# Identity products on TensorE at three hand-overs between the stages of a decoder trunk

## Chip, cores and metric

The kernel runs on one core of one Trainium2 chip. Times are device microseconds (us) of one execution; of several executions the median is given. A core has five engines with instruction streams of their own: TensorE (PE; its weight loads, which overlap the products, are listed as PEld), VectorE (DVE), ScalarE (ACT), GpSimd (POOL) and SyncE (SP), which issues the transfers. They wait for each other through semaphores. TensorE's clock is granted at one of two levels, 1.2 or 2.4 GHz; the profile lists it as a share of the higher.

## What is computed

Two layers on 256 tokens of 1024 channels, all in float32. Cut to the order of the steps:

```python
h = x
mix = s5_mixer(rmsnorm(h, g0), ...)          # state space mixer, ends in z = g @ w_glu; val * sigmoid(gate)
h = h + rmsnorm(mix, g1)                     # hand-over 1
h = h + rmsnorm(dense_swiglu(rmsnorm(h, g2), w1, w3, w2), g3)     # hand-over 2 behind it
kb, vb = shared_kv(h, kv_norm, w_kv, positions)
mix = moba_mixer(rmsnorm(h, g0), w_q, w_o, kb, vb, ...)           # attention, ends in o @ w_o
h = h + rmsnorm(mix, g1)                     # hand-over 3
h = h + rmsnorm(moe_swiglu(rmsnorm(h, g2), router, w1, w3, w2), g3)   # top 2 of 8 experts
```

## The kernel before

The 256 tokens lie in two tiles of 128 partitions (`NT` = 2), the 1024 channels in eight blocks of 128 (`KT` = 8). Each engine's program is written out by hand as one stream, and semaphores set the order.

All large products have float32 weights that arrive in pieces of 1 MB through a ring of seven buffers (`raw`). ScalarE makes a rounded copy of each piece (`high`, `make_high`, L509), VectorE the rest (`low`, `make_low`, L939), and TensorE takes each product as three: high times high, high times low, low times high (`mm3`, L1210 to L1212), each with 128 x 512 results. `up_half` runs one piece against two tiles of tokens: 24 such products. Eight PSUM banks of 512 float32 columns take the results.

The stages stand in TensorE's stream in this order: the state space mixer and its GLU (products with `s5_w_glu`, into banks 0 to 7), the dense feed forward (`dense`, results in banks 4 to 7), K and V, Q, attention, the output product (banks 0 to 3), the routing, and the eight experts in a loop.

At a hand-over the stage's result is normed and added to the residual `x`. ScalarE squares the rows and sums them (L486) and takes the root (L493); VectorE takes the reciprocal (L787), multiplies by it and by the gains (L999) and adds to `x` (L1001), one tile of tokens after the other, and raises `added_0`, `added_1` or `added_2` for each. TensorE waits for these in `transposes` (L1291), which turns the eight blocks of each tile, by a matmul in its transpose mode against the identity `ident`, into four banks, first tile first. When the second tile's blocks are in a bank, VectorE multiplies by the norm's gains (`by_channel`, L1008), ScalarE rounds (L525), VectorE makes the rest (L1012), bank after bank; TensorE waits for the first two of the four (`channels_ready`) and starts the next stage. At hand-over 3, into the routing, banks 4 to 7 take the transposes. TensorE waits for all four multiplied banks (`moe_v`) and makes the router's products of 8 columns (L1466). VectorE splits a weight piece (L939), multiplies, makes the normed rows for the experts (L1103, L1107), clears the sums, and then reads the router's result (L1115), chooses the experts and places the tokens; TensorE counts places (L1473 to L1477) and gathers the tokens of the first expert (`gather_half`, L1486).

`glu_out` is raised by VectorE at each of the four products of value and gate of the GLU (L989), two for each half of the channels. Attention's products (L1432 to L1436 the scores, two of which add the mask by a product with the identity) are plain float32 products; each stands as two instructions in the profile.

Of the kernel before, what the change touches and what calls it, by code (L numbers as in the profile page):

```python
# [14 lines left out]
P = 128  # L15
D = 1024
S = 256
NT = S // P
# [104 lines left out]
def trunk(nc, a, out):  # L123

    ctx = ExitStack()
    with ctx:
        def sb(name, shape, dt=F32):
            return ctx.enter_context(nc.sbuf_tensor(name, shape, dt))
# [3 lines left out]
        def sem(name):  # L132
            if name not in sems:
                sems[name] = ctx.enter_context(nc.semaphore(name))
            return sems[name]
# [8 lines left out]
        ident = sb("ident", [P, P])  # L144
# [53 lines left out]
        ps = ctx.enter_context(nc.psum_tensor("ps", [P, 8, BK], F32))  # L198
# [1006 lines left out]
        def _(pe):  # L1205
            mm = nc.tensor.matmul
# [12 lines left out]
            def channels_ready(name):  # L1219
                pe.wait_ge(sem(name), 2)  # L1220
                second_half.append(name)

            def up_half(banks, lhs, n, k, i=0, at=None):

                split_ready(n, i)
                if k == 1 and second_half:
                    pe.wait_ge(sem(second_half.pop()), 4)
                w = split_of(n if at is None else at)
                for b, bank in enumerate(banks):
                    for f in range(4):  # L1230
                        last = mm3(ps[:, bank, :], lhs(b, 4 * k + f), [t[:, f, :] for t in w],
                                   k == 0 and f == 0, k == 1 and f == 3)
                last.then_inc(sem("used"), 1)
# [23 lines left out]
            def dense():  # L1257

                at = {q: FFN0 + c for c, q in enumerate(FFN_ORDER)}
                for j in range(FULL + 2):  # L1260
                    if j <= FULL:
                        if j >= 1:
                            pe.wait_ge(sem("gate_ready"), after(0, j - 1, NT - 1, NT))
                        up_half(range(NT), by_token, at[("w1", j, 0)], 0)
                    if j >= 1:
                        m = width(FFN_ORDER, j - 1, FULL + 1) // P
                        turn_hidden(0, j - 1, NT, m)
                    if j <= FULL:
                        up_half(range(NT), by_token, at[("w1", j, 1)], 1)
                    if j >= 1:  # L1270
                        pe.wait_ge(sem("hidT_ready"), after(0, j - 1, NT - 1, NT))
                        for k in range(m // 2):
                            down_half(at[("w2", j - 1, k)], k, NT, j == 1 and k == 0, j > FULL and k == m // 2 - 1)
                    if j < FULL:
                        for k in range(2):
                            up_half([2 + b for b in range(NT)], by_token, at[("w3", j, k)], k)

            def by_token(b, kt):

                return [t[:, kt, b * P:(b + 1) * P] for t in xT]  # L1280

            def transposes(src, ready, name, bank=0):


                for t in range(NT):
                    if ready:
                        pe.wait_ge(sem(ready), t + 1)
                    for b in range(4):
                        for k in range(2):
                            kt = 2 * b + k  # L1290
                            last = nc.tensor.transpose(ps[:, bank + b, k * S + t * P:k * S + (t + 1) * P],  # L1291
                                                       src[:, t, kt * P:(kt + 1) * P], ident[:])
                        if t == NT - 1:
                            last.then_inc(sem(name), 1)
# [20 lines left out]
            for b in range(NB):  # L1315
                pe.wait_ge(sem("ca_ready"), b + 1)
                for four in range(b * GB, (b + 1) * GB, 4):
# [3 lines left out]
                    for g in range(four, four + 4):  # L1321
                        mm(quarter(0, g)[:, CH:P], bstk[:, g, 0:2 * CH], response(g)[:, 0:P - CH], start=False,
                           stop=False, tile_position=(0, 32 * (g % 4)))
                    for g in range(four, four + 4):
                        last = mm(quarter(0, g)[:, 0:2 * CH], ident[0:2 * CH, 0:2 * CH], dI[0:2 * CH, g, :],
                                  start=False, stop=True, tile_position=(0, 32 * (g % 4)))
# [70 lines left out]
            for n in range(NT):  # L1397
                for c in range(4):
                    up_half([4 * n + 2 * (c // 2) + t for t in range(NT)], by_half, GLU0 + 4 * n + c, c % 2)

            transposes(x, "added_0", "ffn_transposed")
            channels_ready("ffn_xT")
            dense()

            transposes(x, "added_1", "kv_transposed")
            channels_ready("kv_xT")
            for n in range(KV0, Q0):
                c, k = divmod(n - KV0, 2)
                up_half([2 * c + t for t in range(NT)], by_token, n, k)

            pe.wait_ge(sem("k_copied"), 2 * NT)
            transposes(x, None, "q_in_transposed")
            pe.wait_ge(sem("k_turned"), 2 * NT)
            pe.wait_ge(sem("v_copied"), 2 * NT)
# [43 lines left out]
            for n in range(O0, MOE0):  # L1458
                c, k = divmod(n - O0, 2)
                up_half([2 * t + c for t in range(NT)], by_token, n, k)  # L1460

            transposes(x, "added_2", "moe_transposed", 4)
            pe.wait_ge(sem("moe_v"), 4)
            for t in range(NT):
                for kt in range(KT):
                    last = mm(ps[:, 0, t * E:(t + 1) * E], tmpT[:, kt, t * P:(t + 1) * P], wr[:, kt, :],  # L1466
                              start=(kt == 0), stop=(kt == KT - 1))
# [132 lines left out]
```

## Time and profile before

| | |
|---|---|
| three runs | 1726.61, 1723.92, 1727.05 us; median 1726.61 |
| the profiled execution | 1731.92 us, of it 1729.8 from the first to the last instruction (the span) |
| mean granted clock of TensorE | 0.965 |
| busy, share of the span | PE 1585.3 us (92%), PEld 1300.1 (75%), DVE 1215.1 (70%), ACT 972.4 (56%), POOL 12.5 (1%) |
| instructions | 20718, of them 7978 matmuls |

All places in time below are microseconds from the start of the span. A row of the timeline gives start, duration, engine, line, operation, what is written from what, how many instructions are merged, and in brackets how long the engine sat idle before and what ended that. Matmuls are pipelined: the duration of one is longer than the distance to the next, and the pace is read from the starts.

### The profile page before, as it was taken

To read this page: it belongs to the slowest core of one execution; us is meant where nothing else is said; L and a number is where in the kernel's file an instruction comes from. 1 tells how busy PE (TensorE), PEld (TensorE's weight loads), DVE (VectorE), ACT (ScalarE), POOL (GpSimd) and SP (SyncE) were. 2 spreads that over 40 slices of the span, in tenths; PEclk is the share of its full clock that TensorE was granted. 3 is DMA by queue.
4 is the path that set the end of the run, shared out by engine and by line. 5 is a ranking of instruction groups with operands and counts; after the bars stand their busy time and mean duration, and the time that the engine had idled before them with its cause. 6 is when DMAs were issued, how large, how long until landed. Compare 5 with 4: busy or idle time off the path is not lost.

```text
span 1729.8 us, 20718 instructions
## 1 busy us (share of the span) xinstructions
PE 1585.3 (92%) x7978; PEld 1300.1 (75%) x7979; DVE 1215.1 (70%) x963; ACT 972.4 (56%) x781; POOL 12.5 (1%) x52
## 2 busy tenths in 40 slices
PE   1689799979886999998999999999999998999996
PEld 1468688868776888887788788787887886887884
DVE  8974554455545345444887888888888887788885
ACT  5354534444542433434677677676776775676773
POOL 2000000000000000000000000000000000000000
PEclk9989899999895999999999999999999999999998
DMA  4229355544421365554899999999998998899990
GB/s 119 57 80 340 129 176 194 195 158 161 133 73 60 128 192 192 189 186 154 314 372 336 332 373 328 344 371 326 336 379 323 338 379 305 297 369 329 345 379 28
DMA packets 189490, 424.61 MB, mean 245 GB/s; under 512 B 14016, under 2 KB 19264, under 8 KB 189248
## 3 DMA queue, kind: packets, MB, share of 16 engines
q1 hardware_dynamic: 188688, 420.94, 69.1%
q0 software_dynamic: 720, 2.62, 0.4%
q8 instruction: 46, 0.75, 0.2%
q14 instruction: 36, 0.29, 0.0%
HBM read 418.82 MB, written 1.05 MB: 243 GB/s over the span
## 4 chain that ended last, share of the span: by engine, by line
PE 87%; DVE 9%; ACT 2%; issue 2%; POOL 0%; DVEq 0%; ACTq 0%; POOLq 0%
PE ps L1210 26%; PE ps L1212 26%; PE ps L1211 26%; PE ps L1240 2%; PE ps L1486 2%; PE ps L1565 2%; PE ps L1348 1%; DVE s_ca L887 1%; DVE s_ca L885 1%; DVE s_wint L886 1%; DVE xn L999 1%; DVE x L1001 1%; DVE low L939 1%; ACT xn L486 0%; PE ps L1337 0%
## 5 line engine op out<-in xcount | busy, mean ns | idle before, releaser
L939 DVE TENSOR_TENSOR low<-raw,high 128x2048 fp32r<-128x2048 f32 x393 | 897.4, 2291 | 353.3 <-ACT high L509 352.8
L509 ACT ACTIVATE high<-raw 128x2048 fp32r<-128x2048 f32 x393 | 752.2, 1916 | 346.9 <-PE ps L1212 332.8
L1210 PE MATMUL ps<-high,xT_hi 128*128 128x512 f32 x1376 | 547.5, 398 | 28.9 <-issue 18.2
L1212 PE MATMUL ps<-high,xT_lo 128*128 128x512 f32 x1376 | 540.2, 393 | 0.0
L1211 PE MATMUL ps<-low,xT_hi 128*128 128x512 f32 x1376 | 539.7, 392 | 0.0
L1210 PEld LDWEIGHTS ps<-high,xT_hi 128*128 128x128 f32 x1376 | 261.2, 190 | 88.3 <-issue 23.6
L1212 PEld LDWEIGHTS ps<-high,xT_lo 128*128 128x128 f32 x1376 | 260.7, 189 | 55.5
L1211 PEld LDWEIGHTS ps<-low,xT_hi 128*128 128x128 f32 x1376 | 261.3, 190 | 52.7 <-issue 0.2
L1210 PE MATMUL ps<-high,hidT_hi 128*128 128x512 f32 x592 | 232.3, 392 | 2.6 <-DVE hidT_lo L957 2.6
L1212 PE MATMUL ps<-high,hidT_lo 128*128 128x512 f32 x592 | 231.3, 391 | 0.0
L1211 PE MATMUL ps<-low,hidT_hi 128*128 128x512 f32 x592 | 231.3, 391 | 0.0
L541 ACT ACTIVATE hidT_hi<-ps 128x512 fp32r<-128x512 f32 (+1 forms) x75 | 43.0, 592 | 178.1 <-PE ps L1240 178.1
L1210 PEld LDWEIGHTS ps<-high,hidT_hi 128*128 128x128 f32 x592 | 111.8, 189 | 26.3 <-DVE hidT_lo L957 3.0
L1212 PEld LDWEIGHTS ps<-high,hidT_lo 128*128 128x128 f32 x592 | 111.7, 189 | 23.4
L1211 PEld LDWEIGHTS ps<-low,hidT_hi 128*128 128x128 f32 x592 | 111.7, 189 | 22.9
L957 DVE TENSOR_TENSOR hidT_lo<-ps,hidT_hi 128x512 fp32r<-128x512 f32 (+1 forms) x75 | 49.8, 679 | 52.4 <-ACT hidT_hi L541 52.4
L551 ACT ACTIVATE late<-ps 128x512 f32<-128x512 f32 x63 | 37.0, 599 | 40.0 <-PE ps L1212 25.4
L1240 PE MATMUL ps<-ident,late 128*128 128x128 f32 x296 | 42.8, 274 | 5.6 <-DVE late L973 5.6
L973 DVE TENSOR_TENSOR late<-late,ps 128x512 f32<-128x512 f32 x63 | 42.3, 681 | 7.7 <-PE ps L1212 7.7
L1240 PEld LDWEIGHTS ps<-ident,late 128*128 128x128 f32 x296 | 35.4, 140 | 14.0 <-DVE late L973 4.3
L1486 PE MATMUL ps<-onehot,xg_hi 128*128 128x128 f32 x144 | 38.9, 305 | 1.7 <-DVE onehot L1149 1.7
L1486 PE MATMUL ps<-onehot,xg_lo 128*128 128x128 f32 x144 | 39.0, 305 | 0.0
(279 smaller groups left out, 781.4 us busy)
## 6 DMA issues: line engine op xcount, KB each, us to landing
raw<-in_moe_w SPq DMA_DIRECT2D x336, 1024.0 KB, 5.5
raw<-in_ffn_w SPq DMA_DIRECT2D x31, 1024.0 KB, 5.1
raw<-in_s_w_glu SPq DMA_DIRECT2D x8, 1024.0 KB, 10.7
raw<-in_w_kv SPq DMA_DIRECT2D x8, 1024.0 KB, 5.0
raw<-in_w_q SPq DMA_DIRECT2D x4, 1024.0 KB, 5.4
raw<-in_w_o SPq DMA_DIRECT2D x4, 1024.0 KB, 5.1
s_bc<-in_bc SPq DMA_DIRECT2D x1, 2048.0 KB, 11.0
raw<-in_ffn_w SPq DMA_DIRECT2D x4, 512.0 KB, 4.5
```

The costliest lines, as they stand in the source:

```text
L509: nc.scalar.activation(high[:, n % SPLIT, :], raw[:, n % RING, :], ACT.Copy)\
L541: nc.scalar.activation(hidT_hi[:, b, 0:m, :], ps[:, 2 + b, 0:m * P] .rearrange("p (m s) -> p m s", m=m), ACT.Copy)\
L551: nc.scalar.activation(gate_sb[b][:, 0:w], ps[:, b, 0:w], ACT.Silu, scale=rstd[:, b:b + 1] if scaled else 1.0)\
L939: TT(low[:, n % SPLIT, :], raw[:, n % RING, :], high[:, n % SPLIT, :].bitcast(F32), ALU.subtract)\
L957: TT(hidT_lo[:, b, 0:m, :], ps[:, 2 + b, 0:m * P].rearrange("p (m s) -> p m s", m=m), hidT_hi[:, b, 0:m, :].bitcast(F32), ALU.subtract).th ...
L973: ins = TT(hid[b][:, 0:w], gate_sb[b][:, 0:w], up3, ALU.mult)
L1210: mm(out, left[0], right[0], start=first, stop=False)
L1211: mm(out, left[0], right[1], start=False, stop=False)
L1212: return mm(out, left[1], right[0], start=False, stop=last)
L1240: last = nc.tensor.transpose(ps[:, 2 + b, f * P:(f + 1) * P], hid[b][:, f * P:(f + 1) * P], ident[:])
L1486: last = mm(ps[:, 2 * b + half, k * P:(k + 1) * P], xg[part][:, t, kt * P:(kt + 1) * P], onehot[:, t, b * P:(b + 1) * P], start=(t == 0 an ...
L1565: last = mm(ps[:, 4 + q, :], weightedT[:, b, t * P:(t + 1) * P], y_rows[:, b, half * BK:(half + 1) * BK], start=(b == 0), stop=(b == block ...
```

## The change

A helper multiplies the identity by itself, 128 columns in plain float32, into the first 128 columns of a PSUM bank; nobody reads the result. It is called at six places in TensorE's stream: at each of the three hand-overs ahead of the transposes (16, 11 and 11 times) and between the transposes and the wait for the transposed channels (4, 4 and 5 times). In front of the first call TensorE waits for two counts of `glu_out`, after which bank 0 has been read.

```diff
+            def keep_busy(bank, turns):
+
+                for _ in range(turns):
+                    mm(ps[:, bank, 0:P], ident[:], ident[:], start=True, stop=True)
+
             def transposes(src, ready, name, bank=0):
...
+            pe.wait_ge(sem("glu_out"), NT)
+            keep_busy(0, 16)
             transposes(x, "added_0", "ffn_transposed")
+            keep_busy(4, 4)
             channels_ready("ffn_xT")
             dense()
 
+            keep_busy(0, 11)
             transposes(x, "added_1", "kv_transposed")
+            keep_busy(4, 4)
             channels_ready("kv_xT")
...
+            keep_busy(4, 11)
             transposes(x, "added_2", "moe_transposed", 4)
+            keep_busy(0, 5)
             pe.wait_ge(sem("moe_v"), 4)
```

## Rows read from the trace of the kernel before

**Rows 1.** The page's chain that ended last, shares of the span by engine.

```profile
PE 87%; DVE 9%; ACT 2%; issue 2%; POOL 0%; DVEq 0%; ACTq 0%; POOLq 0%
```

**Rows 2.** Timeline of PE around the three hand-overs.

```profile
174.14 0.39 PE L1212 MATMUL ps<-high,xT_lo 128*128 128x512 f32 x1
182.41 1.97 PE L1291 MATMUL ps<-ident,x 128*128 128x128 f32 x8 [7.87 <-DVE x L1001]
184.86 1.97 PE L1291 MATMUL ps<-ident,x 128*128 128x128 f32 x8 [0.49 <-DVE x L1001]
188.99 0.79 PE L1210 MATMUL ps<-high,xT_hi 128*128 128x512 f32 x1 [2.16 <-DVE xT_lo L1012]
...
377.20 0.39 PE L1212 MATMUL ps<-high,hidT_lo 128*128 128x512 f32 x1
382.91 1.97 PE L1291 MATMUL ps<-ident,x 128*128 128x128 f32 x8 [5.32 <-DVE x L1001]
385.36 1.97 PE L1291 MATMUL ps<-ident,x 128*128 128x128 f32 x8 [0.48 <-DVE x L1001]
389.43 0.79 PE L1210 MATMUL ps<-high,xT_hi 128*128 128x512 f32 x1 [2.09 <-DVE xT_lo L1012]
...
523.69 1.97 PE L1291 MATMUL ps<-ident,x 128*128 128x128 f32 x8 [5.32 <-DVE x L1001]
526.15 1.97 PE L1291 MATMUL ps<-ident,x 128*128 128x128 f32 x8 [0.49 <-DVE x L1001]
530.74 7.00 PE L1466 MATMUL ps<-wr,late 128*128 128x8 f32 x32 [2.63 <-DVE late L1008]
```

**Rows 3.** Windows of 1 us: length, five engines' busy time (PE, PEld, DVE, ACT, POOL), PEclk, DMA.

```profile
177.00:178.00 1.00, 0.00 (x0) 0.00 (x0) 0.00 (x0) 1.00 (x2) 0.00 (x0) 0.61 0.93 360
194.00:195.00 1.00, 1.00 (x6) 0.76 (x5) 0.59 (x2) 0.00 (x0) 0.00 (x0) 0.85 0.00 0
382.00:383.00 1.00, 0.09 (x1) 0.09 (x2) 1.00 (x2) 0.11 (x1) 0.00 (x0) 0.51 1.03 371
392.00:393.00 1.00, 1.00 (x5) 0.77 (x5) 0.34 (x1) 0.62 (x1) 0.00 (x0) 0.87 0.00 0
```

**Rows 4.** Timeline of PE: neighbouring products of 512 columns at either clock.

```profile
190.01 0.63 PE L1212 MATMUL ps<-high,xT_lo 128*128 128x512 f32 x1
190.44 0.63 PE L1210 MATMUL ps<-high,xT_hi 128*128 128x512 f32 x1
...
195.45 0.39 PE L1212 MATMUL ps<-high,xT_lo 128*128 128x512 f32 x1
195.68 0.40 PE L1210 MATMUL ps<-high,xT_hi 128*128 128x512 f32 x1
```

**Rows 5.** Timeline of DVE: the GLU's first two sums.

```profile
153.44 1.29 DVE L989 TENSOR_TENSOR mix<-ps,late 128x512 f32<-128x512 f32 x2 [1.77 <-ACT late L641]
```

**Rows 6.** Timeline of PE: float32 products of 128 columns in attention.

```profile
472.27 0.63 PE L1433 MATMUL ps<-mask,ident 128*128 128x128 f32 x2
472.70 0.64 PE L1434 MATMUL ps<-late 128*128 128x128 f32 x2
...
479.52 0.39 PE L1433 MATMUL ps<-mask,ident 128*128 128x128 f32 x2
479.74 0.39 PE L1434 MATMUL ps<-late 128*128 128x128 f32 x2
```

**Rows 7.** A run of transposes alone: timeline of PE, and a window in it.

```profile
75.40 4.24 PE L1348 MATMUL ps<-ident,s_prod 128*128 128x128 f32 x24 [0.72 <-ACT s_sprev L591]
...
78.00:79.00 1.00, 1.00 (x10) 0.95 (x9) 0.86 (x2) 0.66 (x2) 0.00 (x0) 1.00 0.48 96
```

**Rows 8.** Routing: timeline of DVE, and the chain in order (start, us).

```profile
526.01 2.28 DVE L939 TENSOR_TENSOR low<-raw,high 128x2048 fp32r<-128x2048 f32 x1
538.22 0.49 DVE L1115 SCALAR_TENSOR_TENSOR rt<-ps,rstd,rbias 128x8 f32<-128x8 f32 x2
...
545.37 13.90 PE ps L1486 x64
```

## The prediction, made before the change was run

> **What bounds the kernel now.** I read the chain of waits by engine first: TensorE (PE) carries 87% of the chain that ended last [rows 1], so time goes away only where PE's own work gets shorter or where the wait in front of it does. The timelines of the three hand-overs come next [rows 2]. PE ends the GLU at 174.53 (174.14 + 0.39), waits 7.87 us for the first rows of `x`, does 8 transposes, waits 0.49, does 8 more from 184.86, waits 2.16 and starts the dense stage at 188.99. The second hand-over has the same shape: end at 377.59, waits of 5.32 and 2.09, start of the K/V product at 389.43. The third, into routing, has waits of 5.32 and 2.63. In these waits VectorE and ScalarE make the norm and split the transposed rows; the change leaves all of that as it is.
>
> What it can touch is the granted clock. By microsecond [rows 3] it falls within 177 to 178 (0.61 of full speed there, so at about 177.2, 2.7 us after the last GLU product), is back within 194 to 195 (0.85, so at 194.3); falls again at 382.0 (0.51 within 382 to 383), 4.4 us after the last product of the dense stage, and is back at 392.3 (0.87 within 392 to 393). So the dense stage ran its first 5.3 us (188.99 to 194.3) at 1.2 GHz, the K/V product its first 2.8 us. Products of 512 columns start 0.43 us apart there and 0.23 at 2.4 GHz [rows 4]: each us at the low level loses 0.20/0.43 = 0.465 us. That is 2.5 us at the first hand-over and 1.3 at the second: 3.8 us, 0.2% of the run, is about all there is at these two.
>
> **The change part by part.**
>
> The added wait on `glu_out` names two sums that VectorE wrote at 153.44 to 154.73 [rows 5], 20 us before PE comes to it: 0. Behind it on PE stand the turns and then the whole rest of the stream, so if it did hold, all would wait; nothing in the trace lets it hold.
>
> Price of a turn. The trace has no identity times identity, but a product of the same shape and type with the identity as one operand, L1433 (two instructions per product). At the high level the next one starts 0.22 us later, at the low level 0.43 [rows 6]. So 16 turns take 3.5 us high and 6.9 low, against a wait of 7.87; 11 turns take 2.4 or 4.7 against 5.32, twice; 4 turns 0.9 or 1.7 against 2.16 and 2.09; 5 turns 1.1 or 2.2 against 2.63. All fit at either level, with 0.35 to 1 us left at the worst. Cover: the waits themselves. If a turn cost more than 7.87/16 = 0.49 us, the cover at the first hand-over would be gone (rival 3). Below nothing it can't go by itself: the turns make no data anyone waits for, and their banks (0 and 4) are not those that VectorE and ScalarE read meanwhile; what can be gained comes through the clock only.
>
> First group of turns (16, 11, 11). At the high level they end at 178.1 and 380.0, and 4.4 and 2.9 us of idle time are left before the transposes. The clock fell 2.7 and 4.4 us after the last product where nothing was added, so it may or may not last. I take it as even. This decides only the transposes: 8 take 1.97 us at the low level, about 4 a us, and 10 start in one us where it is high [rows 2, 7]. On the path stands the first pair of the second eight, behind which VectorE starts its first multiplication by the gains; the rest runs under VectorE's work. At most 0.3 us a hand-over, half of it taken: 0.3 us for both.
>
> Second group (4 and 4). Here the size lies. From 184.86 the eight transposes (low level, 1.97 us) and four turns (1.7 us) run without a gap to 188.5, and the dense stage follows at 188.99. Before, PE was idle from 186.83 to 188.99. The clock came back 2.8 us after the start of steady work at the second hand-over and 5.3 us after it at the first [rows 2, 3]. Counted from 184.86 instead, it comes back at 187.7 to 190.2, so that 0 to 1.2 us of the dense stage is still slow; counted from 385.36, 388.2 to 390.7, so 0 to 1.3 us. Loss left: 0 to 0.6 us each, middle 0.25 each. The gain is 3.8 - 0.5 = 3.3 us, with the 0.3 from the transposes 3.6 us. Ends: 3.8 - 1.2 = 2.6 below. Above, in an execution where both stages started as the dense stage did here, 2 x 5.3 x 0.465 + 0.6 = 5.5. Behind both starts PE is the bound, so what it saves arrives at the end of the stage.
>
> One rule speaks against this step. PE ran 24 transposes and nothing else from 75.40, in 4.24 us; 10 of them start within 78 to 79 [rows 7], so that 14 at most filled the 2.6 us before. At the low pace 24 take 5.9 us (24 x 1.97/8). Their pace rose to the high one in the middle of a run of transposes (the clock column reads 1.00 at the start of the program too, so I go by the count). The Trainium skill, TensorE: Matmul & The Clock Gate, section Part 4: PE-mode transpose, states that the full clock does not engage for transposes, as they don't count as busy in the same way. By it the steady work would begin with the turns only, and the sum would be that of rival 1; the trace speaks against the rule here.
>
> Third hand-over (11 and 5). 0. VectorE takes the transposed rows only after the split of a weight piece that ends at 528.29 (526.01 + 2.28), and the second eight transposes have ended at 528.12 even at the low level. The router's products (530.74, 7.00 us) end at 537.74, but VectorE reads them at 538.22 behind its own work [rows 2, 8]: a faster router waits. Its products have 8 columns, and after them PE waits for VectorE's choice of experts, so I expect the clock down again by the gather at 545.37. The worst is an overrun of the five turns; 2.2 us fit into 2.63, and the 0.5 us between 537.74 and 538.22 lies behind.
>
> Sum: -3.6 us. The profiled execution took 1731.92 (span 1729.8) and would take 1728.3. The three times have the median 1726.61, 5.3 lower; the gain is a number of microseconds at fixed places and carries over: 1726.6 - 3.6 = **1723.0 us**. The three times spread by 3.1 us, which I put down in part to where the clock falls and rises.
>
> **The rivals.**
>
> 1. The clock falls in the rest of the waits and the transposes do nothing to lift it. Then steady work begins with the four turns at 186.8 and 387.3, the clock is back 2.8 to 5.3 us later (189.6 to 192.1 and 390.1 to 392.6), and 2.2 to 4.7 us and 0 to 2.2 us of slow start are saved: 1.0 to 2.2 and 0 to 1.0 us, about 2.1 in all: 1724.5. At its far end turns of a constant matrix don't count at all: 1726.6. For it: the idle time left, 4.4 us and 2.9 us, is as long as what dropped the clock before. Against it: [rows 7], and the products with the identity among the attention's ran at both levels like any other, the pace doubling between 472.70 and 479.52 [rows 6].
>
> 2. The third hand-over pays as well: the clock, kept up, lasts through routing into the gather. Its 64 products take 13.90 us [rows 8]; at twice the clock 6.95 less, 1716.1 with the 3.6. Against it: 15 us of eight-column products and idle time lie between the turns and the gather, far more than the 2.7 to 4.4 us after which the clock fell.
>
> 3. Slower: the turns overrun the waits. Both operands are the same tile; if its load can't run under the turn before, a turn costs load plus stream, 0.85 at the low level. Then 16 turns take 13.6 us against 7.87 (+5.7) and 11 take 9.4 against 5.32 (+4.1), less the 3.6: 1726.6 + 9.8 - 3.6 = 1732.8. It decides from 0.49 us a turn. Against it: L1433 with a fresh load each time goes at 0.22 [rows 6].
>
> **How the numbers follow.** Forecast 0.67, rival 1 0.20, rival 2 0.06, rival 3 0.07. About 0.2%, 3.45 us, is what a measurement of this kernel can tell from no change; faster means below 1723.16. The forecast of -3.6 lies right at that edge (2.6 to 5.5): I give 0.42 of its 0.67 to faster, as the median shown lies in the upper part of its three runs, and 0.25 to the same. Rival 1 goes to the same, rival 2 to faster, rival 3 with 0.05 to slower and 0.02 to the same. Faster 0.48, same 0.47, slower 0.05. The range takes in the forecast's ends (1721.1 to 1724.0) widened by some 1.5 us for the medians, and rival 1 up to nearly no gain: 1720.0 to 1726.5. Rivals 2 and 3 are left out.
>
> **What would show it.** Right: turns 0.22 us apart; dense and K/V start at the same distance from the last `x` rows as before (about 4.1 us), with a granted clock of 1.00 at once or within 1.3 us; products 0.23 apart from there; the routing stage as before. Wrong: the clock still 0.50 for over 2 us of the dense stage (rival 1), the gather at 7 us (rival 2), or transposes that start more than 0.1 us behind the addition that frees them (rival 3).

## Result, and the profile after

| | before | after |
|---|---|---|
| median of 11 executions each | 1731.08 us (1723.92 to 1735.97) | 1715.92 us (1713.66 to 1720.45) |
| ratio, with its 95% interval | | 0.9917 [0.9899, 0.9935] |
| the profiled execution, and its span | 1731.92, 1729.8 | 1720.32, 1718.1 |
| instructions, of them matmuls | 20718, 7978 | 20922, 8080 |

The change is faster by 0.83% (the ratio is taken over all executions and is not the quotient of the two medians, which is 0.9912). The forecast was 1723.0, 3.6 us less than before; against a before of 1726.6 the ratio is worth 14.3 us, four times as much. So the first reading is an account by place: where in the two traces do the 11.7 us between the spans lie?

The profile after, timeline of TensorE (PE) around the three hand-overs (start, duration, engine, line, what is written from what, and in brackets the idle time before and what ended it). The lines of the program have moved: the transposes are L1296, the turns (a turn is one product of the identity by itself, two matmul instructions) L1285, the router L1478, the gather L1498.

```profile
175.56 0.39 PE L1212 MATMUL ps<-high,xT_lo 128*128 128x512 f32 x1
175.79 3.73 PE L1285 MATMUL ps<-ident 128*128 128x128 f32 x32
183.83 1.97 PE L1296 MATMUL ps<-ident,x 128*128 128x128 f32 x8 [4.31 <-DVE x L1001]
186.28 1.97 PE L1296 MATMUL ps<-ident,x 128*128 128x128 f32 x8 [0.49 <-DVE x L1001]
188.04 1.83 PE L1285 MATMUL ps<-ident 128*128 128x128 f32 x8
190.41 0.50 PE L1210 MATMUL ps<-high,xT_hi 128*128 128x512 f32 x1 [0.54 <-DVE xT_lo L1012]
190.75 0.39 PE L1211 MATMUL ps<-low,xT_hi 128*128 128x512 f32 x1
190.98 0.40 PE L1212 MATMUL ps<-high,xT_lo 128*128 128x512 f32 x1
...
376.12 0.39 PE L1212 MATMUL ps<-high,hidT_lo 128*128 128x512 f32 x1
376.34 2.62 PE L1285 MATMUL ps<-ident 128*128 128x128 f32 x22
381.82 1.09 PE L1296 MATMUL ps<-ident,x 128*128 128x128 f32 x8 [2.87 <-DVE x L1001]
384.28 1.97 PE L1296 MATMUL ps<-ident,x 128*128 128x128 f32 x8 [1.36 <-DVE x L1001]
386.04 1.82 PE L1285 MATMUL ps<-ident 128*128 128x128 f32 x8
388.34 0.50 PE L1210 MATMUL ps<-high,xT_hi 128*128 128x512 f32 x1 [0.48 <-DVE xT_lo L1012]
...
525.12 1.09 PE L1296 MATMUL ps<-ident,x 128*128 128x128 f32 x8 [2.87 <-DVE x L1001]
527.58 1.97 PE L1296 MATMUL ps<-ident,x 128*128 128x128 f32 x8 [1.36 <-DVE x L1001]
529.34 2.07 PE L1285 MATMUL ps<-ident 128*128 128x128 f32 x10
532.17 5.00 PE L1478 MATMUL ps<-wr,late 128*128 128x8 f32 x32 [0.77 <-DVE late L1008]
...
546.81 0.44 PE L1498 MATMUL ps<-onehot,xg_hi 128*128 128x128 f32 x1 [1.75 <-DVE onehot L1149]
```

These answer to [rows 2]. The dense stage starts 4.13 us after the last eight transposes in both traces (188.99 - 184.86 before, 190.41 - 186.28 after), the K/V product 4.07 and 4.06 us after them. So the way from these transposes to the next stage has not changed; but the second and third product of the dense stage now start 0.23 us apart (190.75 and 190.98), and the first takes 0.50 us where [rows 2] has 0.79: the stage starts at the full clock. The windows of 1 us (length, busy time of PE, PEld, DVE, ACT, POOL, then the granted clock and DMA) answer to [rows 3]:

```profile
182.00:183.00 1.00, 0.00 (x0) 0.00 (x0) 0.97 (x2) 0.00 (x0) 0.00 (x0) 0.91 0.00 0
184.00:185.00 1.00, 1.00 (x6) 1.00 (x7) 0.97 (x1) 0.96 (x2) 0.00 (x0) 0.50 0.00 0
189.00:190.00 1.00, 0.87 (x5) 0.67 (x4) 1.00 (x3) 0.24 (x2) 0.00 (x0) 0.68 0.54 205
190.00:191.00 1.00, 0.58 (x3) 0.50 (x4) 1.00 (x3) 0.43 (x2) 0.00 (x0) 1.00 0.00 0
...
387.00:388.00 1.00, 0.85 (x5) 0.66 (x4) 1.00 (x3) 0.28 (x1) 0.00 (x0) 0.69 0.54 197
388.00:389.00 1.00, 0.66 (x3) 0.57 (x4) 1.00 (x3) 0.43 (x2) 0.00 (x0) 1.00 0.00 0
```

The clock fell at 182.8 all the same (0.91 within 182 to 183), and was back within 189 to 190 and 387 to 388: just ahead of the dense stage and of the K/V product. Now the account, from the starts in both timelines. The loop over the experts is measured from the first of the transposes that stand at the end of each expert (L1554 before, L1566 after):

```profile
802.46 0.60 PE L1554 MATMUL ps<-ident,late 128*128 128x128 f32 x4
```

and of after:

```profile
804.20 0.60 PE L1566 MATMUL ps<-ident,late 128*128 128x128 f32 x4
```

| stretch | before | after | difference |
|---|---|---|---|
| start to the end of the GLU | 174.53 | 175.95 | +1.42 |
| to the start of the dense stage | 14.46 | 14.46 | 0.00 |
| dense stage | 188.60 | 186.10 | -2.50 |
| to the start of K/V | 11.84 | 11.83 | -0.01 |
| K/V and attention, to the transposes of `added_2` | 134.26 | 136.78 | +2.52 |
| routing, to the gather | 21.68 | 21.69 | +0.01 |
| gather and first expert, to its last transposes | 257.09 | 257.39 | +0.30 |
| the loop over the experts, to the end | 927.38 | 913.94 | -13.44 |
| span | 1729.84 | 1718.14 | -11.70 |

The dense stage gives the 2.5 us of the forecast. The K/V product gives its 1.3 us too: to the next transposes it takes 43.66 us, before 44.98. Attention hides that: from its transposes to those of `added_2` it takes 62.51 us, before 58.66 (the granted clock was 0.50 in the windows 474 to 475 and 476 to 477, where before has 0.91 and 1.00). Two later profiles lose the same there, both of kernels with all groups of turns (62.5 us); the other eleven, before among them, have 58.6 to 58.7. And 13.4 us come from a stage some 270 us behind the last of the turns, in which no line of the program is different. In the waits of TensorE, the line of the loop's first product, L1210, shows it. Before (us in all, times, longest):

```profile
PE ps L1210 <- issue: 18.2, 7, 7.3
```

After:

```profile
PE ps L1210 <- issue: 6.1, 2, 5.9
```

"Issue" is time in which the engine waited for nothing that the profile shows. The timeline of before says where: at the loop's jump back, between the last product of a round (L1565) and the first of the next.

```profile
952.49 1.88 PE L1565 MATMUL ps<-late 128*128 128x512 f32 x4
955.48 0.49 PE L1210 MATMUL ps<-high,xT_hi 128*128 128x512 f32 x1 [1.12 <-issue]
...
1461.60 2.31 PE L1565 MATMUL ps<-late 128*128 128x512 f32 x5
1471.20 0.79 PE L1210 MATMUL ps<-high,xT_hi 128*128 128x512 f32 x1 [7.29 <-issue]
1471.79 0.63 PE L1211 MATMUL ps<-low,xT_hi 128*128 128x512 f32 x1
1472.22 0.63 PE L1212 MATMUL ps<-high,xT_lo 128*128 128x512 f32 x1
```

After, the same place in the loop:

```profile
952.74 3.59 PE L1577 MATMUL ps<-late 128*128 128x512 f32 x8
955.77 0.79 PE L1210 MATMUL ps<-high,xT_hi 128*128 128x512 f32 x1
956.40 0.40 PE L1211 MATMUL ps<-low,xT_hi 128*128 128x512 f32 x1
```

Before, five jumps cost 1.12, 1.06, 1.30, 1.37 and 7.29 us, 12.1 of the 18.2 us (5.9 more stand in the loop's first round, behind the transposes shown above, in both kernels), and after the long one the products go 0.43 apart for a while, since the clock has fallen. After, there is no idle time at these jumps. The rounds between the first and the last take 127.3 to 127.5 us before (134.9 with the long stall) and 126.1 to 126.2 after. The DMA view of the stretch 900 to 1400 shows what goes with it. Before:

```profile
q1 hardware_dynamic: 72566, 172.54, 94.5%
q8 instruction: 8, 0.13, 0.1%
q14 instruction: 14, 0.11, 0.1%
```

After:

```profile
q1 hardware_dynamic: 73515, 174.49, 95.4%
q14 instruction: 14, 0.11, 0.1%
```

Eight packets of instructions of 0.13 MB / 8 = 16 KB on queue q8 came in before, two a round, the second 2.4 to 2.8 us ahead of the idle time; after, there are none. The long idle time of before has a third packet within it (one in the DMA view of 1464 to 1471), and so has each of the long ones below.

### The profile page after: what moved, and what is told of

The parts are those of the page before. It is cut to its first block, busy times and chain, and to the rows that moved or that the text cites. A ratio compares the mean times of both kernels' runs of the same rounds, so it can differ in the third digit from the quotient of the medians.

```text
span 1718.1 us, 20922 instructions
## 1 busy us (share of the span) xinstructions
PE 1592.3 (93%) x8080; PEld 1310.8 (76%) x8081; DVE 1215.2 (71%) x963; ACT 972.5 (57%) x781; POOL 14.1 (1%) x52
## 4 chain that ended last, share of the span: by engine, by line
PE 88%; DVE 8%; ACT 2%; issue 2%; POOL 0%; DVEq 0%; ACTq 0%; POOLq 0%
PE ps L1210 27%; PE ps L1212 26%; PE ps L1211 26%; PE ps L1240 2%; PE ps L1577 2%; PE ps L1498 2%; PE ps L1353 1%; DVE s_ca L887 1%; DVE s_wint L886 1%; DVE s_ca L885 1%; DVE xn L999 1%; DVE x L1001 1%; ACT xn L486 0%; PE ps L1342 0%; DVE late L1008 0%
## 5 line engine op out<-in xcount | busy, mean ns | idle before, releaser
L1210 PE MATMUL ps<-high,xT_hi 128*128 128x512 f32 x1376 | 547.5, 398 | 13.6 <-issue 6.1
L1210 PEld LDWEIGHTS ps<-high,xT_hi 128*128 128x128 f32 x1376 | 260.2, 189 | 69.3 <-issue 8.6
L1210 PE MATMUL ps<-high,hidT_hi 128*128 128x512 f32 x592 | 233.0, 394 | 2.6 <-DVE hidT_lo L957 2.6
L1210 PEld LDWEIGHTS ps<-high,hidT_hi 128*128 128x128 f32 x592 | 111.8, 189 | 28.0 <-DVE hidT_lo L957 3.1
L1498 PE MATMUL ps<-onehot,xg_hi 128*128 128x128 f32 x144 | 38.9, 305 | 1.7 <-DVE onehot L1149 1.7
L1498 PE MATMUL ps<-onehot,xg_lo 128*128 128x128 f32 x144 | 39.0, 306 | 0.0
```

What stands on the lines that cost most here:

```text
L1210: mm(out, left[0], right[0], start=first, stop=False)
L1498: last = mm(ps[:, 2 * b + half, k * P:(k + 1) * P], xg[part][:, t, kt * P:(kt + 1) * P], onehot[:, t, b * P:(b + 1) * P], start=(t == 0 an ...
```

## The experiments

**Theory (place of the code).** The 51 turns add 204 instructions (20922 - 20718) ahead of the loop in TensorE's stream and so shift the loop's code. At its old place TensorE must fetch instructions in each round; at the new one it need not. If what matters is where the loop lies against the borders of packets, an amount that fills whole packets should undo it, and 64 turns of four instructions were taken to be one: 16 KB over 256 instructions of 64 bytes. (The Trainium skill, Runtime: NRT & Kernel Launch, section What's in a NEFF, states the 64 bytes.) **Rival (clock).** The turns at the hand-overs make all of the gain, through clock and phase of what follows. Turns at the very start of the program, where TensorE waits 35.6 us for its first work, tell them apart: they shift the code and touch no hand-over.

**51 turns at the start, none at the hand-overs** (against the changed kernel).

```diff
             pe.wait_ge(sem("ident_ready"), 1)
+            keep_busy(0, 51)
             pe.wait_ge(sem("v_grouped"), 1)
...
-            pe.wait_ge(sem("glu_out"), NT)
-            keep_busy(0, 16)
             transposes(x, "added_0", "ffn_transposed")
-            keep_busy(4, 4)
...
```

> The same 51 turns stand at the start of TensorE's program, where it waits some 35 us for its first data, and none at the hand-overs. Theory A (place of the code): the gain of the changed kernel comes mostly from the expert loop, whose instructions stand 51 turns further back in TensorE's stream; the loop's rounds take 126.1 us instead of 127.3 to 127.5, the last one 126.1 instead of 134.9, the instruction queue q8 shows some 37 packets instead of 46, and the time is some 11.5 us below the kernel before (about 1719.6 against 1731.1), with the clock at the hand-overs as before. Theory B (clock): turns that stand nowhere near a hand-over bring nothing: 1731, rounds of 127.3 and more.

Measured: 1720.08 us, ratio 0.9952 [0.9934, 0.9971]. Rounds of 126.1 to 126.2 us, no idle time at the jumps, no q8 packet in the stretch. The dense stage starts slowly, as in before (first product 0.79 us). The ratio is worth 8.3 us, less than the 11.5 expected: the place of the code alone gives over half of the gain.

**64 turns at the start, none at the hand-overs.**

```diff
+            keep_busy(0, 64)
             pe.wait_ge(sem("v_grouped"), 1)
```

> 64 turns at the start of TensorE's program, none at the hand-overs. A turn is 4 instructions in the profile (two loads, two products); if one takes 64 bytes, 64 turns are 16384 bytes, the size of one packet of q8, so that the expert loop lies against these packets as in the kernel before. Theory A: the time of the kernel before, 1731, rounds of 127.3 and more, as many packets per round as before. Rival (turns at the start help in themselves, or any shift of the code helps): about as the run with 51 turns, 1719 to 1720.

Measured: 1725.27 us, 0.9987 [0.9968, 1.0006]; rounds of 127.3 to 127.5, six idle times of 1.1 to 1.3 us at the ends of rounds, and four q8 packets again between 1250 and 1500:

```profile
q8 instruction: 4, 0.07, 0.1%
```

13 turns more, and the gain of the 51 is gone.

**115 turns at the start (51 + 64), and 26.** Same edit with other numbers.

> 115 turns at the start of TensorE's program (51 + 64), none at the hand-overs. Theory of the code's place: 64 turns put the loop back where it was (64 at the start gave a ratio of 0.9987 and rounds of 127.3 to 127.5 us), so 115 are as 51: ratio 0.995 (about 1720 against 1728), rounds of 126.1 to 126.2, no instruction packet of 16384 B after the first round. Rival, the loop gains only from a certain range of amounts, or the 51 helped in another way: ratio 0.998 to 1.000 and rounds of 127.3.

Measured: 1719.70 us, 0.9951 [0.9931, 0.9971], rounds of 126.1 to 126.2. Within 0.0001 of 51: 64 turns more change nothing, as a period of 64 has it.

> 26 turns at the start of TensorE's program, none at the hand-overs: about half of what separates before from 51 turns. Theory of the code's place: the gain of a round depends on where the loop's jump target lies against a border between two stretches of code of 16384 B, so it is all or nothing: rounds of 126.1 to 126.2 and a ratio of 0.995, or rounds of 127.3 to 127.5 and a ratio of 0.999. Rival, the gain grows with the amount that is put in front: rounds of about 126.8 and a ratio of 0.997.

Measured: 1720.27 us, 0.9944 [0.9925, 0.9962], rounds of 126.1 to 126.2. The whole gain of the code's place, not half of it.

**The second groups of turns alone, at the new place.** 4, 4 and 5 turns between the transposes and the wait for the channels; 38 at the start, so that 51 stand ahead of the loop.

```diff
+            keep_busy(0, 38)
             pe.wait_ge(sem("v_grouped"), 1)
...
-            pe.wait_ge(sem("glu_out"), NT)
-            keep_busy(0, 16)
             transposes(x, "added_0", "ffn_transposed")
             keep_busy(4, 4)
...
```

> Only the turns between the transposes and the next stage stay (4, 4 and 5); the other 38 stand at the start of the program, so the expert loop lies as in the changed kernel. If, as the prediction has it, these few turns bring the clock back by the start of the dense and the K/V product: 3 us below the run with all 51 turns at the start, about 1716.5, and the granted clock 1.00 within 1.3 us of either start. If the turns ahead of the transposes are what holds the clock: no gain over the run with all 51 at the start, about 1719.6, and 3 to 5 us at 1.2 GHz at each start.

Measured: 1715.47 us, 0.9922 [0.99, 0.9945], as the whole change. Its timeline at the first hand-over:

```profile
185.51 1.97 PE L1296 MATMUL ps<-ident,x 128*128 128x128 f32 x8 [0.49 <-DVE x L1001]
187.28 1.56 PE L1285 MATMUL ps<-ident 128*128 128x128 f32 x8
189.65 0.50 PE L1210 MATMUL ps<-high,xT_hi 128*128 128x512 f32 x1 [0.81 <-DVE xT_lo L1012]
```

Four turns behind the transposes are enough for a dense stage at the full clock, and here for the K/V product too. The four turns take 1.56 us here and 1.83 in the profile after: the clock comes back within them, 1.0 us after the first turn here (0.84 within 188 to 189) and 1.6 us after it there.

**The first groups alone** (16, 11 and 11 ahead of the transposes, 13 at the start) **and the third hand-over alone** (11 and 5, 35 at the start).

```diff
+            keep_busy(0, 13)
...
             transposes(x, "added_0", "ffn_transposed")
-            keep_busy(4, 4)
...
```

> Only the turns ahead of the transposes stay (16, 11 and 11), 13 stand at the start of the program, so the expert loop lies as in the changed kernel. The prediction gives these turns 0.3 us at most: about as the run with all 51 turns at the start, 0.995 of the kernel before, with 2.5 to 5 us at 1.2 GHz at the start of the dense and the K/V product. If they hold the clock by themselves: as the changed kernel, 0.992.

Measured: 1719.67 us, 0.9934 [0.9909, 0.9958]: at the lower edge of the interval of the 51 turns that touch no hand-over, and 0.35 us from the next run, measured beside it. The dense stage starts with a product of 0.80 us, at the low level.

```diff
+            keep_busy(0, 35)
...
             keep_busy(4, 11)
             transposes(x, "added_2", "moe_transposed", 4)
             keep_busy(0, 5)
```

> Only the turns of the third hand-over stay (11 and 5), 35 stand at the start. The prediction gives the third hand-over 0: as the run with all 51 at the start, 0.995 of the kernel before, the gather still 13.9 us. If the third hand-over carries a part of the gain (rival 2 of the prediction): 3 us or more below that, 0.993 or less.

Measured: 1720.02 us, 0.9942 [0.9922, 0.9962]: nothing either; the gather still takes 13.9 us.

**The changed kernel once more.** The same text as after.

> The changed kernel itself, as the measure for the other three of this group: 0.992 of the kernel before, expert rounds of 126.1 us.

Measured: 1715.42 us, 0.9917 [0.9889, 0.9946]. Its profiled execution loses nothing in attention (58.6 us there) and has a span of 1713.2 us; its loop takes 913.3 from the first of those transposes to the end. But its K/V product starts at the low level:

```profile
385.24 1.92 PE L1285 MATMUL ps<-ident 128*128 128x128 f32 x8
387.53 0.79 PE L1210 MATMUL ps<-high,xT_hi 128*128 128x512 f32 x1 [0.38 <-DVE xT_lo L1012]
```

The clock was back at 389.4 (0.81 within 389 to 390), 1.8 us into the stage and 4.1 us after the first turn. Of the seven profiles with the second groups one more shows this, the second of the next kernel (2.1 us); in the other five the K/V product starts at the full clock, and the dense stage does in all seven.

**The changed kernel at the old place of the code** (13 turns more at the start, 64 in all), in two measurements.

```diff
+            keep_busy(0, 13)
             pe.wait_ge(sem("v_grouped"), 1)
```

> The changed kernel with 13 turns more at the start of TensorE's program, so that 64 turns in all stand ahead of the expert loop. Theory A: the loop's gain is lost and the clock's gain at the hand-overs is kept: some 3.6 us below the kernel before, about 1727.5, rounds of 127.3 and more. Theory B (clock): as the changed kernel, 1716.

Measured: 1725.46 us, 0.998 [0.9961, 1.0]. The time came as expected, the rounds of its profiled execution did not: 142.1 for the first, then 126.1 to 126.2, with one idle time of 3.27 us at the first jump and then no q8 packet until 1589:

```profile
833.52 0.49 PE L1210 MATMUL ps<-high,xT_hi 128*128 128x512 f32 x1 [3.27 <-issue]
```

> The changed kernel with 13 turns more at the start, once more: 64 turns in all, the loop's code where it was before. Its earlier ratio was 0.998 [0.9961, 1.0], but its profiled execution showed rounds of 126.1 us after a first of 142.1. Theory of the code's place, with the gain of the clock beside it: ratio 0.996 to 0.998 (about 1723 to 1725.5) and rounds of 127.3 in this profile. Rival, the loop is as in the changed kernel and what was lost there came from its first round alone: rounds of 126.1 again, with the first over 140.

Measured: 1728.09 us, 0.9996 [0.9975, 1.0017]. The ratio missed the 0.996 to 0.998 of the theory. This profile has the theory's rounds of 127.1 to 127.3, one of 134.7, and idle times at the jumps as before, so one kernel shows both patterns:

```profile
1207.19 0.49 PE L1210 MATMUL ps<-high,xT_hi 128*128 128x512 f32 x1 [1.12 <-issue]
```

**The second groups alone at the old place** (51 turns at the start, 64 in all): the gain of the clock by itself. Against the second groups at the new place:

```diff
-            keep_busy(0, 38)
+            keep_busy(0, 51)
```

> The second groups of turns alone (4, 4 and 5, between the transposes and the wait for the transposed channels) and 51 turns at the start: 64 in all, so the loop's code lies as it does in the kernel before, and the gain of the clock stands by itself. By the sum of two terms (64 at the start 0.9987, second groups 3.3 to 4.5 us below): ratio 0.996 to 0.9975, about 1721 to 1723 where before is 1727, rounds of 127.3 and a last stage that starts about 3 us earlier than with turns at the start alone. Rival, what the clock brings at the hand-overs is lost again in the loop whose code lies badly: ratio 0.999 to 1.000, with one or more rounds of 134 us.

Measured: 1725.06 us, 0.9976 [0.9959, 0.9993], just outside the sum's 0.9975. The loop is reached at 799.29, 3.4 us earlier than with 64 turns at the start alone (802.68), as the clock's gain wants it; but its profiled execution, the slowest of its twelve at 1732.10, then shows the rival's round of over 134 us, and it changes pattern on the way:

```profile
1079.94 0.49 PE L1210 MATMUL ps<-high,xT_hi 128*128 128x512 f32 x1 [1.19 <-issue]
...
1202.56 3.59 PE L1574 MATMUL ps<-late 128*128 128x512 f32 x8
1212.81 0.79 PE L1210 MATMUL ps<-high,xT_hi 128*128 128x512 f32 x1 [6.66 <-issue]
```

Behind the long idle time two rounds take 126.2 us and no q8 packet comes until 1594; at the loop's end 2.95 us of idle time follow. So at the old place a round has two packets and some 1.2 us of idle time, until a long stall of 3.3 to 7.3 us, at a varying round, ends that. Four of the five profiles have such a stall; in the fifth, 64 turns at the start, none came and the pattern lasted to the end.

**The clock held through the routing.** The changed kernel with turns between the router's products, behind them and behind the places (22 and 12 in place of 11 and 5; one behind each of the 16 router products but the last, 14 behind these, 5 behind the places), 12 at the start, 115 in all.

```diff
+            keep_busy(0, 12)
...
-            keep_busy(4, 11)
+            keep_busy(4, 22)
             transposes(x, "added_2", "moe_transposed", 4)
-            keep_busy(0, 5)
+            keep_busy(0, 12)
...
+                    if (t, kt) != (NT - 1, KT - 1):
+                        keep_busy(3, 1)
             last.then_inc(sem("logits"), 1)
+            keep_busy(3, 14)
...
+            keep_busy(3, 5)
```

> The changed kernel with more turns in the routing stage: 22 and 12 at the third hand-over instead of 11 and 5, one between any two of the router's products, 14 and 5 in the two waits behind it, 12 at the start of the program; 115 in all, 64 more than in the changed kernel, so that the expert loop keeps its place against packets of 16384 bytes. If the clock stays up from the output product to the gather: the gather takes about 7 us instead of 13.9 and the first products of the experts start at 2.4 GHz, some 9 us below the changed kernel, 0.987 of the kernel before. If the routing's waits drop it all the same: as the changed kernel, 0.992, and the gather 13.9 us.

Measured: 1709.31 us, 0.9876 [0.9848, 0.9904], 6.1 us below the changed kernel beside it (1715.42), where some 9 had been expected. The clock was low once more, from 528.0 to 531.4 (0.50 within 528 to 529), and then stayed up to the gather's end. Its 64 products:

```profile
544.47 1.36 PE L1285 MATMUL ps<-ident 128*128 128x128 f32 x10
546.66 0.30 PE L1503 MATMUL ps<-onehot,xg_hi 128*128 128x128 f32 x1 [0.83 <-DVE onehot L1149]
546.80 0.27 PE L1503 MATMUL ps<-onehot,xg_lo 128*128 128x128 f32 x1
...
553.72 0.27 PE L1503 MATMUL ps<-onehot,xg_lo 128*128 128x128 f32 x1
```

They take 7.3 us (546.66 to 553.99) where [rows 8] has 13.90. Behind the gather TensorE waits again, the clock falls at 555.3 (0.64 within 555 to 556, 0.50 within 556 to 557), and the first expert starts at the low level after all: here the expected gain stayed out. This version beats both kernels.

The runs in one table; the two columns on the right are of the profiled executions, the loop's entry by the first of the transposes that end an expert, and from there to the end:

| turns ahead of the loop | at the hand-overs | ratio | entry | to the end |
|---|---|---|---|---|
| 0 (before) | none | 1 | 802.5 | 927.4 |
| 64 | none | 0.9987 | 802.7 | 920.5 |
| 64 | second groups | 0.9976 | 799.3 | 930.6 |
| 64 | all | 0.9980 and 0.9996 | 804.2 and 799.6 | 917.9 and 926.8 |
| 51 | none | 0.9952 | 803.1 | 913.7 |
| 26 | none | 0.9944 | 801.9 | 913.6 |
| 115 | none | 0.9951 | 801.8 | 913.5 |
| 51 | first groups | 0.9934 | 802.1 | 913.6 |
| 51 | third hand-over | 0.9942 | 802.2 | 913.6 |
| 51 | second groups | 0.9922 | 799.6 | 913.7 |
| 51 | all (after), twice | 0.9917 and 0.9917 | 804.2 and 799.9 | 913.9 and 913.3 |
| 115 | all, and the routing held | 0.9876 | 797.6 | 914.2 |

## Why the prediction was wrong

**The step that failed is the sum.** "Sum: -3.6 us ... the gain is a number of microseconds at fixed places and carries over" counted the added instructions by the time that they take where they stand, and by what the clock gives; "what can be gained comes through the clock only" put every other effect of them at nothing. The 204 instructions also move all that stands behind them in TensorE's stream. The five kernels with 26, 51 or 115 turns and no second group lie at 0.9934 to 0.9952, in the mean 0.9945: 9.6 us of 1727 that come from the place of the loop's code. Together with the clock's 4.3 to 4.6 us (below) this makes 13.9 to 14.2 of the 14.3. Three things show it: the turns at the start of the program bring it without any hand-over, 64 in all take it away in four measurements of three kernels, and 115 bring it back. A row that called for the question stood in the waits of before, 18.2 us of "issue" in front of L1210, 12.1 of them at the loop's jump, against a gain of 3.6 that was being worked out, and the prediction did not read it. The Trainium skill, Runtime: NRT & Kernel Launch, section Instruction fetch mechanics, states that instructions are refilled in blocks of 16 KiB, 256 instructions, and that a taken branch whose target is outside the window held must wait for the fetch; the packets of 16 KB, the period of 64 turns and the idle time at the jump agree with it.

**The base and the spread of before.** The three times that the prediction started from, 1723.92 to 1727.05, happened to fall low: the median of eleven is 1731.08, that of later groups of executions 1727.1 to 1731.5, and the profiled execution, which has the long stall, took 1731.92. 25 executions of before, measured beside three of the runs, leave a gap between 1727.14 and 1729.2 and reach to 1735.7. That the upper part has a long stall of some 7 us is argued from the sizes alone; only single profiled executions showed the stall. The 3.1 us between the three times, which the prediction put down in part to the clock, lie below that gap, and no run shows what makes them.

**Added wait: 0, right.** The turns begin 0.23 us after the last GLU product (175.79 after 175.56). **Price of a turn: right.** 16 turns of two instructions take 3.73 us, 0.23 apart; at the low level four take 1.8. They fit into all waits, and rival 3 is out: the transposes start with the addition that frees them (waits on L1001 as before). Its +9.8 us counted only one of the two groups of 11.

**First groups: forecast 0.3 us, measured nothing that can be told from zero** (0.9934 [0.9909, 0.9958] against 0.9952 [0.9934, 0.9971]). The clock fell again in the idle time behind them, and the second eight transposes, which are on the path, take 1.97 us in both traces. Only the first eight at the later two hand-overs went at the full pace in the profile after (1.09 us).

**Second groups: right in mechanism, the size in the medians within the ends, one term too small.** The forecast had 3.3 us, 2.6 to 5.5 with its ends. The medians give 1720.08 - 1715.47 = 4.6 us for the second groups alone and 1719.67 - 1715.42 = 4.3 for all groups against the first alone. The dense stage gained its 2.50 us in full, since no part of it was left at the low level (0 to 1.2 us had been allowed for). For the K/V product 0 to 1.3 us had been allowed; two of seven profiles have 1.8 and 2.1, and in the one of the changed kernel the stage gains 0.5 us (44.49 against 44.98) in place of 1.3. Nor did the prediction price what the moved clock does further on: attention lost 3.9 us in three profiles. **Rival 1 is out as an account of the whole.** The clock was back within 189 to 190, 1.0 to 2.0 us after the first turn at 188.04 and sooner than the 2.8 us at the least that the rival needs; in twelve of the fourteen first and second hand-overs with second groups it took 1.0 to 1.7 us, with the second groups alone 1.0 at both. So the transposes ahead of the turns are the likelier start of the steady work. The two late K/V products (4.1 and 4.4 us after the first turn) lie within the rival's range. The Trainium skill, TensorE: Matmul & The Clock Gate, section Part 4: PE-mode transpose, states that the full clock does not engage for transposes; this trace, like [rows 7], speaks against it, as eight of them took 1.09 us at 381.82 and 1.97 at the low level.

**Third hand-over: 0, right, and rival 2 is out for this change.** In the profile after the router is faster (5.00 us against 7.00), then TensorE waits for VectorE; the distance from the second eight transposes to the gather is 19.23 us after and 19.22 before. What stood against the rival, the idle time and the products of eight columns in between, held: with turns put there the gather does run at the full clock, and the kernel gains 6.1 us. Which of the two lets the clock fall was not separated.

**What stays open.** At the old place of the code the gain of the clock is seen at the loop's entry (some 3 us earlier in two of three profiles; the third is one that lost 3.9 us in attention) but not in the medians: 0.9976, 0.9980 and 0.9996 beside 0.9987. The stall varies in round and size, and with it the time from the entry to the end, 917.9 to 930.6 us: by more than the clock's gain. What sets the long stall, and why the rounds behind it are free, no run here tells, nor what decides between the early and the late K/V clock and whether attention loses 3.9 us. That the q8 packets are TensorE's follows from their place in time, from their coming and going with its code, and from their number over the whole execution, one more for 64 turns more (37 with 51 turns, 38 with 115); it was not tried on another engine.

## What to carry to other kernels

An instruction added to an engine's stream costs its own time and shifts every loop behind it: where waits of "issue" stand at a loop's jump, or instruction packets come in every round, put the same number of idle instructions at a harmless place as a control before a gain or a loss is credited to the edit. To have TensorE's clock up for the next stage, put work into the last wait ahead of that stage: this brought the clock back in time at twelve of fourteen hand-overs, and turns that were followed by 2.9 to 4.3 us of idle time brought nothing that could be told from zero. Then read the clock in the stages behind as well, where its falls can move.

## What was not expected of the hardware

- A loop's place in the stream was worth 0.55% of the time, all or nothing in the five amounts that were run: 0 and 64 turns cost it; 26, 51 and 115 save it, as a period of 64 turns (256 instructions) has it.
- At the new place no q8 packet comes over five rounds of 126 us: nothing of the loop's code is brought in again. At the old place two packets of 16 KB a round come with 0.9 to 1.4 us of idle time at the jump; in four of five profiles one stall of 3.3 to 7.3 us, with a third packet in it, ends that.
- Holding the clock through the 15 us of small products and waits ahead of the gather (531.4 to 546.7) took 52 turns more, and halved the gather's 13.9 us.
- The same kernel started its K/V product at the full clock in one profile and 1.8 us at the low level in another, and lost 3.9 us in attention in the first and nothing in the second.
